# First two input rows of a sublayer formed by VectorE, and their residual add moved to GpSimd

## What was changed

At a seam VectorE now writes rows 0 and 1 of u_hi itself, as y * rstd * gain + (h * gain). The product h * gain of these rows is made by ScalarE ahead of the last output tile, into a part of h_sq. GpSimd adds the two rows of y to h once both rows of u_hi are written; VectorE waits for that before it forms u_lo, and ScalarE before it squares these rows. VectorE updates rows 2 to 7 of h one row at a time, where it took two rows in each operation before.

```diff
--- before.py
+++ after.py
@@ -214,6 +214,7 @@
         y_sq = at("y_sq", [P, 2, 2, T], F32, scratch)
         h_tok = at("h_tok", [P, 2, D], F32, place[0])
         h_sq = sb("h_sq", [KD // 2, 2, T])
+        h_gain = h_sq[:, KD // 2 - 1, :, :]
         arena = place[0]
         hid_place = arena + (PLACE - arena) % 256
         hid_end = hid_place + 2 * KF * ROW * 4
@@ -347,7 +348,7 @@
         s_ss = sem("y_squares_added")
         s_ysqa = sem("last_tile_first_tokens_squared")
         s_ysum = sem("y_sum_ready")
-        s_ha = sem("h_first_tokens_ready")
+        s_h01 = sem("first_two_h_rows_ready")
         s_h = sem("h_group_ready")
         s_hsq = sem("h_squared")
         s_hadd = sem("h_squares_added")
@@ -700,6 +701,10 @@
             pool.memset(w_ba[:, :, :], 0.0).then_inc(s_zero, 1)
 
             for k, (kind, b, _, _) in enumerate(subs):
+                if k:
+                    pool.wait_ge(s_uhi, KD * k + 2)
+                    tok = out_tokens(k - 1)
+                    pool.tensor_tensor(hT[:, 0:2, tok], hT[:, 0:2, tok], yT[:, 0:2, tok], ALU.add).then_inc(s_h01, 1)
                 if kind == "ab":
                     pool.wait_ge(s_used, b + 1)
                     pool.wait_ge(s_hsum, k + 1)
@@ -752,6 +757,8 @@
                     act.wait_ge(s_ss, q - 1)
                 last, tok = i == NBLK - 1, out_tokens(k)
                 if last:
+                    for m in range(2):
+                        act.activation(h_gain[:, m, tok], hT[:, m, tok], ACT.Copy, scale=gain(subs[k + 1][2], norm_of(k + 1), m))
                     act.wait_ge(s_ytile, k + 1)
                     act.activation(y_sq[:, q % 2, 0, tok], ps[:, 2 * blk, tok], ACT.Square).then_inc(s_ysq0, 1)
                     act.activation(yT[:, 2 * blk, tok], ps[:, 2 * blk, tok], ACT.Copy,
@@ -786,14 +793,13 @@
                         act.wait_ge(s_raw[0], 16)
                         act.activation(w_hi[:, 0, RAW // 2:RAW], raw[:, 0, RAW // 2:RAW], ACT.Copy).then_inc(s_hi, 1)
                     for m in (2 * g, 2 * g + 1):
-                        rest = slice(0, T)
-                        if k and m == 0:
-                            first, rest = slice(0, halves(out_tokens(k - 1))[0].stop), slice(halves(out_tokens(k - 1))[1].start, T)
-                            act.wait_ge(s_ha, k)
-                            act.activation(u_hi[:, m, first], hT[:, m, first], ACT.Copy, scale=gain(layer, norm_of(k), m))
+                        if k and m < 2:
+                            continue
                         act.wait_ge(s_h, KD * k + m + 1)
-                        act.activation(u_hi[:, m, rest], hT[:, m, rest], ACT.Copy, scale=gain(layer, norm_of(k), m))\
+                        act.activation(u_hi[:, m, :], hT[:, m, :], ACT.Copy, scale=gain(layer, norm_of(k), m))\
                             .then_inc(s_uhi, 1)
+                    if g == 2 and k:
+                        act.wait_ge(s_h01, k)
                     if g >= 2 and k:
                         square(g - 2)
                 if k == 0:
@@ -1234,12 +1240,20 @@
                     ins = dve.tensor_tensor(ss[:, tok], ss[:, tok], y_sq[:, q % 2, 1, tok], ALU.add)
                 ins.then_inc(s_ss, 1)
 
-            def update_h(k, m0, m1, tok=None, done=s_h):
-
-                m, tok = slice(m0, m1), tok or out_tokens(k - 1)
+            def update_h(k, m0, m1, ready):
+
+                m, tok = slice(m0, m1), out_tokens(k - 1)
                 r = rstd[:, 0:1, tok].to_broadcast([P, m1 - m0, tok.stop - tok.start])
                 step.done(dve.tensor_tensor(yT[:, m, tok], yT[:, m, tok], r, ALU.mult))
-                dve.tensor_tensor(hT[:, m, tok], hT[:, m, tok], yT[:, m, tok], ALU.add).then_inc(done, m1 - m0)
+                dve.tensor_tensor(hT[:, m, tok], hT[:, m, tok], yT[:, m, tok], ALU.add).then_inc(s_h, ready)
+
+            def direct_input(k, layer, m, tok, count):
+
+                step.done(dve.tensor_tensor(yT[:, m, tok], yT[:, m, tok], rstd[:, 0, tok], ALU.mult))
+                ins = dve.scalar_tensor_tensor(u_hi[:, m, tok], yT[:, m, tok], gain(layer, norm_of(k), m), h_gain[:, m, tok],
+                                               ALU.mult, ALU.add)
+                if count:
+                    ins.then_inc(s_uhi, count)
 
             def input_lo(k, layer, g):
 
@@ -1253,11 +1267,15 @@
                 if k:
                     for z, half in enumerate(halves(out_tokens(k - 1))):
                         dve.wait_ge(s_rstd, 3 * k - 1 + z)
-                        update_h(k, 0, 1, half, (s_ha, s_h)[z])
-                    update_h(k, 1, 2)
+                        direct_input(k, layer, 0, half, z)
+                    direct_input(k, layer, 1, out_tokens(k - 1), 1)
+                    update_h(k, 2, 3, 3)
+                    update_h(k, 3, 4, 1)
+                    dve.wait_ge(s_h01, k)
                 for g in range(KD // 2):
-                    if k and g + 1 < KD // 2:
-                        update_h(k, 2 * g + 2, 2 * g + 4)
+                    if k and 0 < g < KD // 2 - 1:
+                        update_h(k, 2 * g + 2, 2 * g + 3, 1)
+                        update_h(k, 2 * g + 3, 2 * g + 4, 1)
                     if k == 0 and g == 2:
                         dve.wait_ge(s_hi, 1)
                         dve.tensor_tensor(w_lo[:, 0, RAW // 2:RAW], raw[:, 0, RAW // 2:RAW],
```

## What the kernel has to compute

```python
def rms_norm(x, g):
    y = x * lax.rsqrt(jnp.mean(x * x, axis=-1, keepdims=True) + NORM_EPS)
    return y * g

h = jnp.concatenate([meta, x], axis=1)          # 272 tokens x 1024
for i in range(2):
    g = norm_gains[i]
    y = swiglu(rms_norm(h, g[0]), ffn_w_gate[i, 0], ffn_w_up[i, 0], ffn_w_down[i, 0])
    h = h + 0.5 * rms_norm(y, g[1])
    u = rms_norm(h, g[2])
    y = mixer_ab(u, ...) if i % 2 == 0 else mixer_cd(u, ...)
    h = h + rms_norm(y, g[3])
    y = swiglu(rms_norm(h, g[4]), ffn_w_gate[i, 1], ffn_w_up[i, 1], ffn_w_down[i, 1])
    h = h + 0.5 * rms_norm(y, g[5])
return h[:, N_META:]
```

## Baseline

| | before |
|---|---|
| median of 3 runs | 1091.76 us (1091.02 to 1092.56) |
| profiled execution | 1091.33 us, span 1089.4 us |
| TensorE (PE) busy | 1076.4 us, 99% |
| VectorE (DVE) busy | 703.7 us, 65% |
| ScalarE (ACT) busy | 544.7 us, 50% |
| GpSimd (POOL) busy | 1.6 us, 13 instructions |
| granted clock of TensorE | 0.999 |

### Its profile

One profiled execution on the slowest core, in us unless ns is written; L12 is line 12 of the kernel. 1 busy time (PEld: TensorE's weight loads), 2 busy tenths in 40 slices (PEclk: granted clock), 3 DMA queues, 4 the chain that ended last, 5 costly groups with the idle time before them and its releaser, 6 DMA issues.

```text
span 1089.4 us, 19370 instructions
## 1 busy us (share of the span) xinstructions
PE 1076.4 (99%) x8599; PEld 1045.9 (96%) x8599; DVE 703.7 (65%) x770; ACT 544.7 (50%) x635; POOL 1.6 (0%) x13
## 2 busy tenths in 40 slices
PE   9999999999999999999999999999999999999997
PEld 8999999999999999999999999999999899999986
DVE  6755654588996777655546755654568877665552
ACT  5644343467564755343544644443465766444441
POOL 0000000000000000000000000000000000000000
PEclk9999999999999999999999999999999999999999
DMA  9666556857841445564554655555543345566451
GB/s 315 195 190 184 183 174 165 163 111 188 171 146 40 156 155 174 175 193 148 177 181 130 217 180 169 184 172 176 165 141 117 117 155 161 188 194 202 146 174 39
DMA packets 173072, 180.02 MB, mean 165 GB/s; under 512 B 7508, under 2 KB 165804, under 8 KB 172988
## 3 DMA queue, kind: packets, MB, share of 16 engines
q1 hardware_dynamic: 172668, 177.66, 53.9%
q10 hardware_dynamic: 320, 1.11, 0.3%
HBM read 177.05 MB, written 1.71 MB: 164 GB/s over the span
## 4 chain that ended last, share of the span: by engine, by line
PE 89%; DVE 6%; ACT 2%; issue 1%; DMA 1%; DVEq 0%; SPq 0%; ACTq 0%
PE ps L1814 24%; PE ps L1815 23%; PE ps L1816 23%; PE ps L1920 5%; PE ps L1905 2%; PE ps L1903 2%; PE ps L1904 2%; PE ps L1887 1%; PE ps L1848 1%; PE ps L1851 1%; PE ps L2045 1%; PE ps L1852 1%; DVE hT L1242 1%; DVE yT L1241 1%; ACT w_hi L731 1%
## 5 line engine op out<-in xcount | busy, mean ns | idle before, releaser
L1814 PE MATMUL ps<-u,w_hi 128*128 128x272 f32 (+1 forms) x1648 | 474.6, 288 | 1.2 <-DVE w_lo L1193 0.9
L1816 PE MATMUL ps<-u,w_hi 128*128 128x272 f32 (+1 forms) x1648 | 469.4, 285 | 0.0
L1815 PE MATMUL ps<-u,w_lo 128*128 128x272 f32 x1296 | 371.4, 287 | 0.0
L1193 DVE TENSOR_TENSOR w_lo<-raw,w_hi 128x2048 fp32r<-128x2048 f32 (+1 forms) x129 | 285.6, 2237 | 78.7 <-ACT w_hi L731 78.7
L1814 PEld LDWEIGHTS ps<-u,w_hi 128*128 128x128 f32 x1648 | 310.0, 188 | 3.3 <-issue 1.3
L1816 PEld LDWEIGHTS ps<-u,w_hi 128*128 128x128 f32 x1648 | 310.2, 188 | 0.0
L731 ACT ACTIVATE w_hi<-raw 128x2048 fp32r<-128x2048 f32 (+1 forms) x129 | 240.1, 1871 | 124.2 <-PE ps L1816 122.9
L1815 PEld LDWEIGHTS ps<-u,w_lo 128*128 128x128 f32 x1296 | 244.1, 188 | 0.3
L1814 PE MATMUL ps<-hid,w_hi 128*128 128x272 f32 x528 | 151.3, 286 | 0.0
L1815 PE MATMUL ps<-hid,w_lo 128*128 128x272 f32 x528 | 151.3, 286 | 0.0
L1816 PE MATMUL ps<-hid,w_hi 128*128 128x272 f32 x528 | 151.3, 286 | 0.0
(11 more groups left out here) (353 smaller groups left out, 1181.4 us busy)
## 6 DMA issues: line engine op xcount, KB each, us to landing
raw<-ffn_w_up SPq DMA_DIRECT2D x33, 1024.0 KB, 5.4
raw<-ffn_w_gate SPq DMA_DIRECT2D x32, 1024.0 KB, 5.3
raw<-ffn_w_down SPq DMA_DIRECT2D x24, 896.0 KB, 4.8
raw<-ab_w_in SPq DMA_DIRECT2D x16, 1024.0 KB, 13.8
raw<-ffn_w_down SPq DMA_DIRECT2D x12, 1024.0 KB, 5.1
raw_far<-ffn_w_gate SPq DMA_DIRECT2D x11, 1024.0 KB, 5.1
raw_far<-ffn_w_up SPq DMA_DIRECT2D x11, 1024.0 KB, 5.1
raw<-cd_w_in SPq DMA_DIRECT2D x9, 1024.0 KB, 5.5
```

What stands on the lines that cost most here:

```text
L1193: dve.tensor_tensor(dst, src, w_hi[:, n % NW, 0:rows(n) * CB].bitcast(F32), ALU.subtract)\
L1814: pe.matmul(o, wh, rhs_hi[:, kk, tok], start=first and kk == 0, stop=False)
L1815: pe.matmul(o, wl, rhs_hi[:, kk, tok], start=False, stop=False)
L1816: ins = pe.matmul(o, wh, rhs_lo[:, kk, tok], start=False, stop=last and kk == rows(n) - 1)
```

## Timing with the edit

New time over old: 1.0051, so slower.

| | before | after |
|---|---|---|
| median | 1091.64 us (6 runs) | 1096.87 us (1095.64 to 1101.42, 6 runs) |
| ratio after to before | | 1.0051, 95% interval 1.0038 to 1.0065 |
| profiled execution | 1091.33 us | 1097.26 us |
| span | 1089.4 us | 1095.3 us |
| VectorE busy | 703.7 us | 712.3 us, 800 instructions |

The change made the kernel 0.5% slower. A second set of ten runs, on another occasion, gave 1095.35 us beside 1092.19 us, a ratio of 1.0027 (1.0015 to 1.0040). Both intervals lie above 1, so the change is slower; the medians differ by 5.2 us in the first set and by 3.2 us in the second.

A forecast was written before the change was run, and what follows sets the result against it. TensorE was taken to bound the kernel. Weighing a blocked add (1.2 to 4.9 us lost), at a little over one half, against side-by-side reads (2.5 us gained, 1089.3 us) gave 1093.9 us, range 1089.2 to 1096.4 us.

The forecast's parts named there:

- two-input reads of VectorE and GpSimd would exclude each other: At each seam, VectorE loses the length of GpSimd's 128x544 add if both cannot read SBUF together; a little over one half.
- the row held back would be row 2: At a seam, TensorE's next hold after its start is row 2, which it took at 213.41 us before the change.
- it would come 0.25 to 1.0 us later: Blocked by GpSimd's add, the row held back comes 0.25 to 1.0 us later than before, 1.2 to 4.9 us in all.
- ScalarE's 0.41 us leaves the chain: At the seam's start, VectorE writes u itself, so ScalarE's rounding of row 0 (210.54 to 210.95) no longer delays TensorE.
- TensorE starts 0.45 us earlier: At the first seam, TensorE resumes near 210.65 us instead of 211.10, after 0.45 us idle before.
- without a clash row 2 would be taken 0.5 us sooner: At each seam, TensorE could take row 2 near 212.9 us instead of 213.41: 0.5 us a seam, 2.5 us over five.
- the later rows can bear the fixed cost of one-row updates: On VectorE at a seam, row-by-row updates add about 0.2 us per pair of rows, which later rows can bear.
- the case that was held the likelier: VectorE blocked by GpSimd's add at the seams, 1.2 to 4.9 us in all; chance a little over one half.
- the other case, 1089.3 us: At the seams both engines read SBUF side by side, so the 0.5 us a seam stays gained: 1089.3 us.

## Looking back

### Why the change is slower, and why the prediction was right in direction and short in size

**Main cause, shown.** GpSimd's two-input add of 128x544 is released just as VectorE starts on rows 2 and 3 of h, and it keeps VectorE's two-input add of row 2 from finishing: 1.41 us where the same operation takes 0.44 us. ScalarE cannot round row 2 until then, and TensorE waits 1.0 us for it at every seam. With GpSimd filling memory for as long a time instead, so that it read nothing (this kernel leaves the update of two rows of h out), the add took 0.44 us and the kernel 1091.81 us, level with the kernel before. With a GpSimd add put into the kernel before, and besides it no more than ScalarE's wait for it, the kernel took 1097.45 us against 1091.82. With the add moved back to VectorE the changed kernel took 1093.33 us. By length of stage the clash costs 0.96 us a seam. The one-row updates give 0.38 us back (alone, they took the kernel before from 1091.82 to 1090.78 us), and 0.57 us is the net loss in each of four stages.

**Second part, the mixer's seam.** At the first seam, ahead of the retention and delta mixer, the loss does not end with row 2. VectorE must also form the low part of the third weight chunk, and it does so behind its work on h, u and the squares. These are the rows of VectorE there: first the kernel before, then the changed one, both from the timeline.

```profile
221.22 0.44 DVE L1275 TENSOR_TENSOR h_sq<-h_sq 128x272 f32<-128x272 f32 x1
221.84 4.49 DVE L1193 TENSOR_TENSOR w_lo<-raw,w_hi 128x2048 fp32r<-128x2048 f32 x2 [0.17 <-ACT w_hi L731]
```

```profile
223.13 0.44 DVE L1293 TENSOR_TENSOR h_sq<-h_sq 128x272 f32<-128x272 f32 x1
223.49 2.28 DVE L1199 TENSOR_TENSOR w_lo<-raw,w_hi 128x2048 fp32r<-128x2048 f32 x1
```

And the matmul that needs it, before and after, from the timeline of TensorE:

```profile
224.19 0.39 PE L1814 MATMUL ps<-u,w_hi 128*128 128x272 f32 x1 [0.63 <-DVE w_lo L1193]
```

```profile
225.83 0.39 PE L1832 MATMUL ps<-u,w_hi 128*128 128x272 f32 x1 [1.58 <-DVE w_lo L1199]
```

Before, VectorE was idle for 0.17 us ahead of this step, as ScalarE's part was ready last, by that little; after, VectorE comes to it straight from the squares, 1.65 us later. Measured from the first rstd of the seam (the start of ScalarE's first record that writes it), TensorE takes the chunk after 15.21 us before and 16.73 us after, 1.5 us lost. Most of what is added to VectorE's queue in that seam arrives there: with the one-row updates alone the chunk is 0.3 us late (15.52), with the direct rows (rows 0 and 1 of u_hi written by VectorE) and the one-row updates without a clash 0.8 us (16.01), and with the add of 0.72 us on VectorE itself 1.3 us (16.53). The clash adds 0.7 us to the 0.8. This is also part of why the change without its clash was level with before and not faster: four stages gained 0.36 to 0.47 us each, 1.6 us together, and the mixer lost 0.8 us by this chunk. By that sum it would have taken 1091.0 us; it took 1091.81, with an interval from 1090.7 to 1092.8.

Summed for the whole change: 4 stages of 0.57 us and 1.5 us make 3.8 us, with 1091.8 us for the kernel before 1095.6 us. The two medians are 1096.87 us, and 1095.35 us beside a kernel before of 1092.19.

**What stays open.** In the profiled executions the mixer stage lost another 2.0 us (and 2.4 us in a second trace of the same kernel). In the middle of the mixer a matrix, dN, is stored to memory and loaded again in another layout, blk_a, on which VectorE goes on. From the issue of the store to the issue of the load that waits for it, it took 6.95 us before and 10.41 us after; here are the two issues in the changed kernel, from the timeline of the DMA queue's engine:

```profile
264.46 0.34 SPq L651 DMA_DIRECT2D a_dram<-dN  x1
274.87 3.24 SPq L657 DMA_DIRECT2D blk_a<-a_dram  x9
```

And this is VectorE's first step on the loaded data, before and after, from its timeline:

```profile
275.89 0.28 DVE L1333 TENSOR_SCALAR blk_a<-blk_a 72x256 f32<-72x256 f32 x1
```

```profile
279.51 0.29 DVE L1351 TENSOR_SCALAR blk_a<-blk_a 72x256 f32<-72x256 f32 x1 [1.73 <-DMA blk_a<-a_dram]
```

Before, VectorE did not wait for the load; after, it waits 1.73 us, which is most of the 2.0 us, and a later weight chunk reaches TensorE late for it:

```profile
288.81 0.36 PE L1832 MATMUL ps<-u,w_hi 128*128 128x272 f32 x1 [2.14 <-DVE w_lo L1199]
```

Counted from the first rstd, the step on blk_a starts 3.50 us later than before, as much as the whole stage grew; in all seven traces beside the kernel before the two agree within 0.1 us. The four traces with the direct rows and work of GpSimd at that seam show the slow store (9.3, 9.7, 10.2 and 10.4 us) and VectorE waiting for the load (0.57 to 1.73 us); the other four (6.2, 6.5, 6.95 and 7.5 us) show neither. But two of the slow ones are the slowest execution of their set, and the median of ten runs of the changed kernel (1095.35 us) leaves no room for 2 us more on top of the 3.8. Whether the later start of the loads makes the store slow, or chance does, was not separated. The kernel with the change at this seam only took 1093.44 us against 1092.19, with an interval that reaches from no loss to 2.3 us.

**The prediction, step by step.**

- That two-input reads of VectorE and GpSimd would exclude each other (given a little over one half), that the row held back would be row 2, and that it would come 0.25 to 1.0 us later: right. It came 0.58 us later in the first seam and cost 0.57 us in each of four stages.
- That ScalarE's 0.41 us leaves the chain and TensorE starts 0.45 us earlier: right in kind; it started 0.32 us sooner after rstd. But its worth was none: TensorE then runs out of rows at row 2, and the one-row updates alone, with the late start, reached the same stage length, 199.40 us.
- That without a clash row 2 would be taken 0.5 us sooner, 2.5 us over five seams: too large. It was taken 0.38 us sooner in the first seam, four stages gained 0.36 to 0.47 us, the mixer lost, and with GpSimd only filling memory the kernel took 1091.81 us, no gain.
- That the later rows can bear the fixed cost of one-row updates, so that a seam loses only what row 2 loses: right at four seams, wrong at the mixer's. This is the step that failed. It looked at the rows of u alone and put at nothing what VectorE has to do behind them: the third weight chunk, where 1.5 us was lost and not 0.57. With it the sum is 1095.6 us, still inside the stated range. In the profiled execution (1097.26 us) what goes beyond it arose behind that chunk, most of it at the store and load in the mixer, whose cause is open; the prediction had no term for that either. The second median, 1095.35 us, leaves no room for such a part. The same kernel's two medians lie 1.5 us apart, so that the first falls outside the range and the second inside it is in part chance.
- The forecast of 1093.9 us lay low in the case that was held the likelier: 1.2 to 4.9 us on top of 1091.8 is 1093.0 to 1096.7 us, with its middle near 1094.8. The forecast was pulled down toward the other case, 1089.3 us, and the range ended at 1096.4 us, below the top of the likelier case and 0.5 us under the first median.

### What to carry to other kernels

An add handed to GpSimd is not free when VectorE runs an add with two SBUF inputs at the same time and that add is on the path; ask which instruction of VectorE will be running when the GpSimd one is released. When an operation leaves the path, look for the next hold: here row 2 was 2 us behind row 0, and what was won ahead of it was waited for again. Follow VectorE's work at a seam to the last consumer of its queue, weight preparation included, and not only to the last row of the input.

### What the runs showed of the hardware

- A blocked VectorE instruction shows as a long record without idle time: 1.41 us for 0.44 (128x272), 1.83 us for 0.73 (128x544). By the records it ended 0.30 us after GpSimd's in the first case and 0.58 us after it in the second.
- GpSimd's two-input add of 128x544 in f32 took 1.35 to 1.49 us, about twice VectorE's 0.73 us. By the ratio that the Trainium skill gives, page "GPSIMD Engine Reference", section "3.1 Elementwise — side-by-side cycle accounting" (1.96 for 2048 elements), it would be 1.43 us, an estimate; the runs agree.
- GpSimd fills of 128x544, three in 1.78 us, ran beside VectorE's adds and slowed none.
- VectorE's SCALAR_TENSOR_TENSOR is a little slower than its TENSOR_TENSOR: 0.50 against 0.44 us for 128x272, 0.36 against 0.30 us for 128x136.
